# Expert weights rounded one whole unit at a time on ScalarE

**Trace summary.** One profiled execution on the slowest core, in us unless ns is written; L12 is line 12 of the kernel. 1 busy time (PEld: TensorE's weight loads), 2 busy tenths in 40 slices (PEclk: granted clock), 3 DMA queues, 4 the chain that ended last, 5 costly groups with the idle time before them and its releaser, 6 DMA issues.

```text
span 1989.9 us, 26085 instructions
## 1 busy us (share of the span) xinstructions
PE 1882.4 (95%) x9172; PEld 1582.0 (79%) x9172; DVE 1591.9 (80%) x1923; ACT 1076.8 (54%) x1236; POOL 72.2 (4%) x108
## 2 busy tenths in 40 slices
PE   5899988999999989988999999999999999999996
PEld 4688876788877878888888888888888888888885
DVE  7985777776777555576898988989989899898996
ACT  3312132322223242334787877878778778787784
POOL 0000002010100010001000000000000000000000
PEclk9999989899999999997999999999999999999998
DMA  7422233355554413224798998989989899899992
GB/s 301 168 96 77 86 128 138 106 205 197 190 191 169 148 59 111 68 87 170 278 374 315 360 361 335 364 316 370 370 313 363 317 373 372 310 361 350 350 368 81
DMA packets 72783, 482.43 MB, mean 242 GB/s; under 512 B 8208, under 2 KB 8464, under 8 KB 19344
## 3 DMA queue, kind: packets, MB, share of 16 engines
q1 hardware_dynamic: 61200, 439.64, 58.1%
q0 software_dynamic: 11520, 41.95, 5.9%
HBM read 480.51 MB, written 1.05 MB: 242 GB/s over the span
## 4 chain that ended last, share of the span: by engine, by line
PE 88%; DVE 8%; issue 2%; ACT 1%; DMA 0%; POOL 0%; SPq 0%; DVEq 0%; ACTq 0%; POOLq 0%
PE bank L1293 20%; PE bank L1295 20%; PE bank L1294 20%; PE bank L1683 5%; PE bank L1684 5%; PE bank L1686 5%; PE bank L1435 4%; PE bank L1625 2%; DVE spill L872 1%; PE bank L1637 1%; DVE w_lo L780 1%; PE bank L1651 1%; DVE arena L789 1%; DVE arena L872 1%; DVE raw L872 1%
## 5 line engine op out<-in xcount | busy, mean ns | idle before, releaser
L789 DVE TENSOR_TENSOR w_lo<-raw,w_hi 128x1024 fp32r<-128x1024 f32 x452 | 543.8, 1223 | 61.4 <-ACT w_hi L526 41.1
L526 ACT ACTIVATE w_hi<-raw 128x1024 fp32r<-128x1024 f32 x452 | 473.6, 1062 | 98.2 <-PE bank L1295 74.0
L1293 PE MATMUL bank<-w_hi,u_hi 128*128 128x512 f32 x1008 | 402.5, 399 | 3.2 <-DVE u_lo L789 1.5
L1295 PE MATMUL bank<-w_hi,u_lo 128*128 128x512 f32 x1008 | 393.4, 390 | 0.0
L1294 PE MATMUL bank<-w_lo,u_hi 128*128 128x512 f32 x1008 | 392.5, 389 | 0.0
L1293 PE MATMUL bank<-u_hi,w_hi 128*128 128x512 f32 (+1 forms) x912 | 349.2, 383 | 27.9 <-DVE w_lo L780 15.3
L1294 PE MATMUL bank<-u_lo,w_hi 128*128 128x512 f32 (+1 forms) x912 | 345.2, 378 | 0.0
L1295 PE MATMUL bank<-u_hi,w_lo 128*128 128x512 f32 (+1 forms) x912 | 344.7, 378 | 0.0
L789 DVE TENSOR_TENSOR w_lo<-arena,w_hi 128x1024 fp32r<-128x1024 f32 x224 | 272.2, 1224 | 13.7 <-ACT w_hi L526 2.0
L526 ACT ACTIVATE w_hi<-arena 128x1024 fp32r<-128x1024 f32 x224 | 237.9, 1062 | 70.4 <-PE bank L1686 51.6
L513 ACT ACTIVATE w_hi<-raw 128x1024 fp32r<-128x1024 f32 x130 | 136.3, 1056 | 199.7 <-PE bank L1295 182.7
(11 more groups left out here) (167 smaller groups left out, 1789.7 us busy)
## 6 DMA issues: line engine op xcount, KB each, us to landing
raw<-in_ms SPq DMA_DIRECT2D x226, 1024.0 KB, 6.3
arena<-in_ms SPq DMA_DIRECT2D x112, 1024.0 KB, 6.4
raw<-in_ws SPq DMA_DIRECT2D x68, 1024.0 KB, 4.8
raw<-in_ada_t POOLq DMA_DIRECT2D x72, 512.0 KB, 3.7
arena<-in_ada_t SPq DMA_DIRECT2D x6, 1024.0 KB, 20.8
arena<-in_ada_t POOLq DMA_DIRECT2D x8, 512.0 KB, 6.4
h<-in_xt SPq DMA_DIRECT2D x2, 1024.0 KB, 9.1
raw<-in_cb SPq DMA_DIRECT2D x1, 1024.0 KB, 5.1
```

The source lines that it names most:

```text
L526: nc.scalar.activation(w_hi[:, (S0["moe"] + s) % NS, :], half_of(m_slot(n % NRM), s % 2, 0), ACT.Copy).then_inc(hi_done, 1)
L789: return nc.vector.tensor_tensor(out, a, b, op)
L1293: mm(out, lh, rh, start=start, stop=False)
L1295: return mm(out, ll, rh, start=False, stop=stop)
```

**Old kernel.**

| | before |
|---|---|
| median time, us | 1994.51 |
| time of the profiled execution, us | 1991.7 |
| span of its profile, us | 1989.9 |
| mean granted TensorE clock | 0.976 |
| TensorE busy | 1882.4 us (95%) |
| VectorE busy | 1591.9 us (80%) |
| ScalarE busy | 1076.8 us (54%) |
| DMA, mean over the span | 242 GB/s |
| TensorE in the chain of waits | 88% |

**Task.**

```python
def moe_swiglu(h, w_router, wg, wu, wd):
    logits = jnp.einsum('bld,de->ble', h.astype(jnp.float32), w_router.astype(jnp.float32))
    top_logits, top_idx = lax.top_k(logits, TOP_K)
    top_w = jax.nn.softmax(top_logits, axis=-1)
    combine = jnp.einsum('blk,blke->ble', top_w, jax.nn.one_hot(top_idx, N_EXPERTS, dtype=jnp.float32))
    out = jnp.zeros(h.shape, jnp.float32)
    for e in range(N_EXPERTS):
        out = out + combine[..., e:e + 1] * swiglu(h, wg[e], wu[e], wd[e]).astype(jnp.float32)
    return out
...
    for l in range(DEPTH):
        ...
        if l % 2 == 0:
            y = swiglu(v, ffn_wg[l // 2], ffn_wu[l // 2], ffn_wd[l // 2])
        else:
            y = moe_swiglu(v, router_w[l // 2], moe_wg[l // 2], moe_wu[l // 2], moe_wd[l // 2])
```

**Patch.** In the expert loop ScalarE no longer rounds half s+4 after half s. After each odd half s it rounds the whole unit of halves s+3 and s+4 in one instruction of 2048 columns, and raises `hi_done` by two. VectorE does its two subtractions of 1024 columns then, both after the odd half. The roundings ahead of the loop and all other stages are as they were.

```diff
+            def mhi_unit(s, it):
+
+                n = s // 2
+                act.wait_ge(mraw_in[n % NRM], it * (16 * MOE_U // NRM) + 16 * (n // NRM + 1))
+                act.wait_ge(sub_used, it * MOE_S + (S0["moe"] + s + 1 - NS + 1))
+                slot = (S0["moe"] + s) % NS
+                nc.scalar.activation(w_hi[:, slot:slot + 2, :].rearrange("p s n -> p (s n)"), m_slot(n % NRM),
+                                     ACT.Copy).then_inc(hi_done, 2)
+
@@ scalar, expert loop
-                        mhi(s + NS, it)
+                        if s % 2:
+                            mhi_unit(s + NS - 1, it)
@@ vector, expert loop
-                        mlo(s + NS, it)
+                        if s % 2:
+                            mlo(s + NS - 1, it)
+                            mlo(s + NS, it)
```

**Estimate beforehand.** The prediction took TensorE to set the expert stage's pace, with refills outlasting their one unit of cover. It added about 100 us for refills and 30 us for SiLU and the copy to 1994.5, giving 2120 us, range 2080 to 2155.

**Outcome.** The kernel now needs 8.7% more time.

The changed kernel takes 2166.05 us (median of two runs, 2164.71 and 2167.39) against 1994.51 us. The ratio is 1.0871, with a 95% interval from 1.0841 to 1.0902: 8.7% slower, 171.5 us. In the profiled execution the span went from 1989.9 to 2162.2 us, 172.3 us more.

A forecast was written before the change was run, and what follows sets the result against it.

The forecast's parts named there:

- The direction: Whole kernel: slower by over 2% at 0.94, within 2% at 0.05, faster by over 2% at 0.01.
- The cause: Expert-stage weight ring: one unit (2.72 us) covers a refill whose first half is ready 3.3 us after release, 0.6 us late.
- The width of the instruction: ScalarE's rounding in the expert stage: 2048 columns take an estimated 1.99 us, from 0.60 us for 512 and 1.06 for 1024.
- the 1.3 us: Strongest way to no slowdown: wide rounding takes near 1.3 us, first half ready within 2.7 us, kernel stays at 1995 us.
- SiLU and the copy ahead of one rounding: Each of 56 column blocks: about 1 us added, less 0.44 us of transposes hidden in the wait; about 30 us more.
- two units take 3.3 + 2.72 = 6.0 us: Expert-stage ring: 6.0 us instead of 5.44 per two units, 0.3 us more per unit, about 100 us over 336 units.
- The terms let cancel: Expert stage: scatter matmuls cover some waits, gather copies ahead of a rounding lengthen others; taken to cancel.
- The unrounded sum: Whole kernel: 1994.5 + 130 us, before rounding down to 2120 us.

**Why the prediction fell short.**

Forecast were 2120 us and a range up to 2155; measured were 2166.05 us. The direction, the mechanism and most of the sum held, and one term was mis-sized.

**The cause held.** A weight passes from ScalarE, which rounds it, to VectorE, which subtracts, and to TensorE, through a ring of four halves, two units. The prediction said that this ring leaves one unit of matmuls (2.72 us) to cover a refill of 3.3 us, once nothing is rounded until both slots of a unit are free. In the trace of the changed kernel the refill takes 3.31 us, three times in a row per column block, and matmuls that never waited on `w_lo` in this stage before wait for it 148 times. This missing cover is the main cause of the 171.5 us, as taking it away showed: with six halves in the ring, and the wide instruction and the grouping kept, the kernel took 2004.55 us, 12 us above the 1992.27 us of the kernel before on the same chip. With the grouping kept and the rounding done in two narrow instructions it took 2033.01 us, since then the first half is ready within the cover in all but one place per block.

**The width of the instruction held.** The estimate for one rounding of 2048 columns was 1.99 us, from those of 512 and 1024; measured were 1.916 us, and not the 1.3 us by which the change would have cost nothing. So ScalarE saves 0.21 us of the 2.12 us of two narrow instructions, and it saved them on an engine that waited for TensorE anyway. The Trainium skill, "VectorE: DVE Perf Modes", section "The TRN2 errata — SBUF-src ops pay a fixed extra latency per instruction", has 224 cycles plus one per column at 1.2 GHz for ScalarE, an estimate of 1.89 us for this instruction; the trace agrees within 2%. By that rule the saving is one fixed cost per pair, an estimated 0.19 us, against the 0.21 us measured.

**SiLU and the copy ahead of one rounding held.** Once per block of six units ScalarE has both to do before it rounds, and the prediction put about 1 us per block on the chain for them. The refill there is 4.31 against 3.31 us, and with the rounding moved ahead of both the kernel took 2120.91 us, 45.1 us less than the changed kernel.

**The step that failed: "two units take 3.3 + 2.72 = 6.0 us".** The sum put one refill and one unit of matmuls end to end, and priced the unit at 2.72 us. That is its rate in a stream without waits. A unit that starts after a wait and whose end is itself waited for takes 3.03 us. That is 0.31 us more for each of three units per block, 3 x 56 x 0.31 = 52 us over the 56 blocks, and the page of the changed kernel has 51.9 us more TensorE busy time for the same matmuls. The predicted block was 19.1 us, the measured one 20.03 us, against 16.79 us before. With SiLU and the copy moved behind the rounding the block took 19.12 us, where three refills and three units of 3.03 us make 19.02 us and three of 2.72 us 18.09 us.

How the 0.31 us arises can be read off the timeline of the changed kernel at such a start:

```profile
1419.04 0.19 PEld L1305 LDWEIGHTS bank<-w_hi,u_hi 128*128 128x128 f32 x1 [1.55 <-DVE w_lo L799]
1419.05 0.50 PE L1305 MATMUL bank<-w_hi,u_hi 128*128 128x512 f32 x1 [1.13 <-DVE w_lo L799]
...
1419.38 0.39 PE L1306 MATMUL bank<-w_lo,u_hi 128*128 128x512 f32 x1
...
1419.61 0.40 PE L1307 MATMUL bank<-w_hi,u_lo 128*128 128x512 f32 x1
```

The first weight load starts together with its matmul, and not 0.23 us ahead of it as the others do, so it is no longer hidden: the second matmul starts 0.33 us after the first instead of 0.23. And the last matmul counts with its full 0.39 us from start to end, where in a stream it counts with its 0.23 us of spacing, 0.16 us more. The spacing of the others is 0.23 instead of 0.227 us, some 0.04 us over the unit. The ends of matmuls are modelled in the profile, so the split among the three is less sure than their sum. The Trainium skill, "TensorE: Matmul & The Clock Gate", section "Single matmul latency", gives (398 + N) / 2.4 ns for a single bf16 matmul at full clock, an estimate of 379 ns for 512 columns; the trace has 389 ns, in fp32r.

**The terms let cancel nearly did.** 56 blocks at 3.24 us more would be 181 us, the measured difference is 172 us: between the blocks, in scatter, gather and the first, shorter block of an expert, about 9 us are given back (which of the three gives them was not separated). The unrounded sum of 2124.5 us, with 52 us more and 9 us less, is 2167 us, which is what was measured. The range ended at 2155 us, some 30 us above the unrounded sum, and so had no room for the 52 us.

**What to carry to other kernels.**

In a ring between engines compare two numbers: the time from the release of a slot to the data in it, and the work that the consumer still has in the other slots. Merging two instructions into one worsened both here, since the first half waits for the whole and the rounding waits for both slots. A ring deeper by one unit took the loss away (2004.55 us against 1992.27) but made no gain of it; a gain would need the merged engine to set the pace, which no run here shows. On a chain that alternates between engines, price the consumer's work by its latency (first start to last end, after a wait) and not by its streaming rate; here that was 3.03 against 2.72 us, 52 of the 171.5 us lost.

**What was not expected of the hardware.**

A wait of TensorE costs more than its idle time: each of the restarted units of twelve matmuls took 0.31 us longer, 51.9 us in all beside the 120.4 us of added idle time.

In the changed kernel idle gaps of up to 1.1 us between units, three per block, left the granted clock at 1.00 in every 200 us between 1000 and 2000 us, and so did one of 1.5 us per expert. In the kernel with six halves TensorE was idle for 2.0 us once per expert, and after four of these eight gaps the granted clock fell for 3.4 us to 0.50 (1.2 GHz), at a cost of 1.6 us each; the other four left it at 1.00.
